# Sample key pages turned by 32x32 blocks on VectorE, their scores as small tiled products, and half of the prompt's probabilities scaled on ScalarE

## The chip, the cores and the metric

The kernel runs on one core of a Trainium2 chip. The metric is the device time of one execution in microseconds (us). Before the change it is 1500.03 us, the median of 3 runs from 1499.89 to 1501.37.

## The reference

The reference is one layer of a hybrid decoder for a prompt of 1024 tokens and 8 samples of 8 new tokens each. Projections, an indexer that picks 256 keys per query, a gated recurrence, gates and an output stage surround what matters here, softmax attention over the picked keys with 8 heads of 64:

```python
s = jnp.einsum('bthd,btkhd->bthk', q, k_sel) * (HEAD_DIM ** -0.5)
s = jnp.where(valid[:, :, None, :], s, -jnp.inf)
p = jax.nn.softmax(s, axis=-1)
return jnp.einsum('bthk,btkhd->bthd', p, v_sel)
```

The prompt attends to its own keys. Each sample attends to 2048 past tokens, which lie in 16 pages of 128 tokens in a paged cache (a page is 128 tokens by 512 key elements, 256 KB, found through a page table), and to its new tokens. The kernel does not gather: the picked set is a bias, 0 or very negative, that is added to the scores of all keys.

## The kernel before, in words

The kernel is one program with an instruction stream per engine (TensorE, VectorE, ScalarE, GpSimd, SyncE), tied together by semaphores. Each engine works strictly in the order of its stream. The stages are normalisation, projection and indexer (to 740 us), prompt and sample attention together (740 to 1027 us), the recurrence, the merge and the output. The change lies in the attention stage.

The order of that stage is written out by hand in a list, `plan`. Every engine walks through the same list and picks the entries that are its own. The prompt's part are 32 rounds, `att_pairs`, each one block of 128 queries (i, with i+1 key blocks of 128) for one pair of heads (k); long and short blocks alternate (7, 0, 7, 0, ..., then 6, 1, then 5, 2, then 4, 3). A round m has these entries:

- Q: the scores of both heads (line 1343), head by head in row halves of the array, into banks 0 and 1, and 2 and 3. It waits until both heads of the round before are through R.
- R: VectorE adds the bias and takes the minimum of the negated scores (line 2161). E: ScalarE's exponential and its sum (line 1866). N: VectorE's reciprocal and scaling (lines 2167 and 2169), for each head alone.
- T: TensorE turns the probabilities by 128x128 blocks (line 1364), one round later; the copies from PSUM are ring entries. A: the product with the values (line 1373), two rounds later.

The samples' part is `smp_plan`, which the function `some` spreads evenly over the rounds:

- K: one key page is turned by four 128x128 transposes on TensorE (line 1381); ScalarE and VectorE copy it from PSUM to `KTb` in turns (lines 1873 and 720). 128 pages.
- S: the scores of one sample for 512 keys: a bias matmul (line 1386) and four products, one per pair of heads, in column strips of 32 (line 1395), against a query spread with zeros (`Qz`). VectorE copies them with a minimum (line 723). A fifth chunk has the 64 new tokens.
- X: the exponential in two halves (line 1871, after a reduction on VectorE, line 2171). P: transposes of the probabilities (line 1404), V: products with the value pages (line 1417), M and O: scaling and the output rows.

K, S, P, O, T and A pass through a ring of PSUM banks: 4, 5 and 6, in short rounds 1 and 3 too. TensorE waits for the copy that empties a bank before it fills it again. SyncE's queue loads the key pages into 8 buffers, the first 6 early, and puts other loads and stores between them in its own order: the store of the prompt's values behind the eighth page, and the loads of `hk` and `hq` for the recurrence at the scores of the last four samples. GpSimd's queue loads the value pages into 14 buffers.

Of the kernel before, what the change touches and what calls it, by code (L numbers as in the profile page):

```python
# [22 lines left out]
ALU = mybir.AluOpType  # L23
# [3 lines left out]
P = 128  # L27
# [13 lines left out]
HH = 4  # L41
# [21 lines left out]
def hybrid_layer(nc, x_p, x_s, p_p, p_s, ck, cv, cki, st, pt, g_pre, g_post, w_in, lbl, hg_g, w_a, w_b, w_o,  # L63
                 w_pg, w_pp, y_p, y_s, k_p, v_p, ki_p, s_p, k_s, v_s, ki_s, s_s):
    with ExitStack() as ctx:
# [156 lines left out]
        NPP, PTC = 3, 2  # L222
        xf = at(Y)
# [8 lines left out]
        n_near = (Z - Y - 3 * SEQ - 2 * SEQ - 2 * HP * 512 - PTC * 512 - SK - P - 28) // AW  # L232
        near = [xf(AW) for _ in range(n_near)]
# [6 lines left out]
        assert 4 * NKP <= 4 * NPG and NVP >= 8 and NVP % 2 == 0  # L240
# [338 lines left out]
        smp_plan = []  # L579
        for b in range(BS + 1):  # L580
            for c in range(n_pch):
                if b < BS:
                    for g in range(4 * c, min(4 * c + 4, NPG)):
                        smp_plan += [("K", b, g)] + ([("X", b - 1, 1)] if b >= 1 and g == 1 else [])
                if (b, c) == (BS, 0):
                    smp_plan += [("X", b - 1, 1)]
                if c == 0 and b >= 2:
                    smp_plan += [("O", b - 2, 0)]
                smp_plan += [("P", b - 1, c)] if b >= 1 else []
                for x in ([c - 1] if c else []) + ([c] if c == n_pch - 1 else []):  # L590
                    smp_plan += ([("S", b, x)] if b < BS else []) + ([("V", b - 1, x)] if b >= 1 else [])
            smp_plan += ([("M", b - 1, 0)] if b >= 1 else []) + ([("X", b, 0)] if b < BS else [])
        smp_plan += [("O", BS - 1, 0)]
# [6 lines left out]
        n_smp = sum(e[0] not in "MX" for e in smp_plan)  # L600
        given = [0, 0]

        def some(share):

            given[0] += share
            while given[1] < len(smp_plan) and (sum(e[0] not in "MX" for e in smp_plan[:given[1] + 1])
                                                <= given[0] * n_smp / (8 * NM) or smp_plan[given[1]][0] in "MX"):
                plan.append(smp_plan[given[1]])
                given[1] += 1
# [1800 lines left out]
```

## Time and profile before

| | |
|---|---|
| Median of 3 runs | 1500.03 us |
| Profiled execution: span of its instructions, which is its own time | 1500.1 us |
| TensorE (PE) busy | 1444.8 us, 96% |
| VectorE (DVE) busy | 925.6 us, 62% |
| ScalarE (ACT) busy | 494.0 us, 33% |
| GpSimd (POOL) busy | 524.9 us, 35% |
| HBM traffic | 121 GB/s over the span |
| Mean granted TensorE clock | 0.989 |

PE is a matmul on TensorE, PEld a weight load, DVE VectorE, ACT ScalarE, POOL GpSimd, SPq and POOLq the DMA queues of SyncE and GpSimd. L1343 is line 1343 of the kernel. A product of 32-bit numbers stands as two matmul records, a transpose as one. Busy time of TensorE is modelled at its ends, since matmuls overlap. In a row, `x8` is the count of instructions that it merges. The shares over the whole span mix stages, so the stage between 740 and 1027 us has to be looked at by itself.

### The profile page before, as it was taken

Reading aid. Unit: us, or ns where it says so; the run is one execution under the profiler, and the core shown is the slowest. Engines: PE = TensorE matmul, PEld = TensorE weight load, DVE = VectorE, ACT = ScalarE, POOL = GpSimd, SP = SyncE. Lnnn points to the kernel's source line nnn. Section 1 sums busy time; section 2 is a strip of 40 time slices with the busy share of each in tenths; the row PEclk is TensorE's granted clock in tenths of the full one; section 3 lists DMA queues with packets and bytes.
Section 4 is the critical chain, followed back from the end, with each engine's and each line's share of the span. In section 5 each row is a group of like instructions: output and inputs, shape, how many; then the busy total and the mean of one; then the engine's idle time right before and its main releaser. Section 6 shows DMA issues by size and latency. Waiting matters only on the chain.

```text
span 1500.1 us, 28877 instructions
## 1 busy us (share of the span) xinstructions
PE 1444.8 (96%) x10644; PEld 1306.9 (87%) x10644; DVE 925.6 (62%) x1670; ACT 494.0 (33%) x916; POOL 524.9 (35%) x548
## 2 busy tenths in 40 slices
PE   8999999999999999999999999988989999998999
PEld 8988999999999999999867666667888998887897
DVE  5348632799999999700176666657984566138222
ACT  5336533122233111112256666662016312333010
POOL 6422252345533223626022222221553354225030
PEclk9999999999999999999999999999989999999999
DMA  7021242132333323121287788864025543223111
GB/s 233 1 85 46 64 132 80 45 102 73 102 118 131 102 73 130 57 71 60 73 299 251 262 289 280 288 215 165 2 86 168 177 149 104 83 79 102 46 36 43
DMA packets 116942, 183.67 MB, mean 122 GB/s; under 512 B 24961, under 2 KB 75202, under 8 KB 116802
## 3 DMA queue, kind: packets, MB, share of 16 engines
q1 hardware_dynamic: 100930, 146.16, 29.2%
q0 software_dynamic: 11264, 34.61, 6.9%
q8 instruction: 85, 1.39, 0.4%
q10 hardware_dynamic: 4608, 1.05, 0.3%
q14 instruction: 55, 0.45, 0.1%
HBM read 147.95 MB, written 33.83 MB: 121 GB/s over the span
## 4 chain that ended last, share of the span: by engine, by line
PE 84%; DVE 7%; ACT 3%; issue 3%; POOL 2%; DMA 0%; ACTq 0%; SPq 0%; DVEq 0%; POOLq 0%
PE PS L1161 32%; PE PS L1238 7%; PE PS L1589 4%; PE PS L1588 4%; PE PS L1587 4%; PE PS L1202 4%; PE PS L1168 3%; PE PS L1381 2%; PE PS L1343 2%; PE PS L1395 2%; PE PS L1373 2%; PE PS L1417 2%; PE PS L1364 2%; PE PS L1443 2%; ACT buf L1873 1%
## 5 line engine op out<-in xcount | busy, mean ns | idle before, releaser
L1161 PE MATMUL PS<-hn_hi,w_two 128*128 128x384 f32 (+1 forms) x1632 | 396.1, 326 | 0.0
L1161 PEld LDWEIGHTS PS<-hn_hi,w_two 128*128 128x128 f32 x1632 | 287.7, 188 | 0.0
L1161 PE MATMUL PS<-hn_lo,w_two 128*128 128x384 f32 (+1 forms) x816 | 266.2, 326 | 0.0
L2104 DVE TENSOR_SCALAR_CACHE_REDUCE buf<-buf,buf 128x384 f32<-128x384 f32 (+6 forms) x224 | 243.4, 1152 | 1.1
L983 POOL TENSOR_TENSOR w_two<-buf,w_two 128x512 fp32r<-128x512 f32 (+1 forms) x153 | 222.3, 1453 | 12.1
L977 POOL CAST w_two<-buf 128x2048 fp32r<-128x2048 f32 (+2 forms) x43 | 75.9, 1766 | 412.0 <-DMA buf<-in_w_in_dram 141.6
L744 POOL DMA_DIRECT2D buf<-in_cache_v_dram x128 | 72.7, 568 | 234.9 <-PE PS L1417 127.4
L1161 PEld LDWEIGHTS PS<-hn_lo,w_two 128*128 128x128 f32 x816 | 153.2, 188 | 0.0
L2161 DVE CUSTOM_DVE_ANT_0 buf<-PS,buf 128x1024 f32<-128x1024 f32 (+7 forms) x64 | 48.5, 758 | 144.6 <-PE PS L1343 109.4
L1873 ACT ACTIVATE buf<-PS 128x512 f32<-128x512 f32 (+4 forms) x200 | 101.6, 508 | 100.1 <-PE PS L1373 65.8
L1587 PE MATMUL PS<-w_two,mix_hi 128*128 128x256 f32 (+1 forms) x352 | 119.9, 341 | 7.1 <-POOL w_two L983 5.2
L1238 PE MATMUL PS<-hn_hi,w_two 128*128 128x384 f32 (+1 forms) x480 | 122.0, 332 | 0.0
L1589 PE MATMUL PS<-w_two,mix_lo 128*128 128x256 f32 (+1 forms) x352 | 119.2, 339 | 0.0
L1588 PE MATMUL PS<-w_two,mix_hi 128*128 128x256 f32 (+1 forms) x352 | 119.1, 338 | 0.0
L1238 PEld LDWEIGHTS PS<-hn_hi,w_two 128*128 128x128 f32 x480 | 85.1, 188 | 5.5
L1835 ACT ACTIVATE buf<-PS 128x768 f32<-128x768 f32 x22 | 17.9, 814 | 215.1 <-PE PS L1161 215.1
L1587 PEld LDWEIGHTS PS<-w_two,mix_hi 128*128 128x128 f32 x352 | 68.6, 195 | 14.8 <-issue 3.9
L1238 PE MATMUL PS<-hn_lo,w_two 128*128 128x384 f32 (+1 forms) x240 | 79.0, 329 | 0.0
L1588 PEld LDWEIGHTS PS<-w_two,mix_hi 128*128 128x128 f32 x352 | 68.1, 194 | 6.5
L1589 PEld LDWEIGHTS PS<-w_two,mix_lo 128*128 128x128 f32 x352 | 68.1, 193 | 6.4
L1381 PE MATMUL PS<-buf,buf 128*128 128x128 f32 x512 | 67.7, 275 | 2.3 <-ACT buf L1873 1.4
L1381 PEld LDWEIGHTS PS<-buf,buf 128*128 128x128 f32 x512 | 56.5, 141 | 10.0 <-issue 7.5
(308 smaller groups left out, 2810.1 us busy)
## 6 DMA issues: line engine op xcount, KB each, us to landing
buf<-in_cache_k_dram SPq DMA_DIRECT2D x128, 256.0 KB, 4.7
buf<-in_cache_v_dram POOLq DMA_DIRECT2D x128, 256.0 KB, 4.9
buf<-in_w_in_dram SPq DMA_DIRECT2D x26, 1024.0 KB, 6.0
gates_scratch<-buf SPq DMA_DIRECT2D x40, 544.0 KB, 3.0
buf<-gates_scratch SPq DMA_DIRECT2D x40, 544.0 KB, 4.8
buf<-in_x_prompt_dram SPq DMA_DIRECT2D x16, 512.0 KB, 4.6
out_dram<-buf SPq DMA_DIRECT2D x20, 256.0 KB, 2.2
out_dram<-buf SPq DMA_DIRECT2D x2, 2048.0 KB, 8.0
```

The costliest lines, as they stand in the source:

```text
L744: eng.dma_start(dst, cache[0][bass.ds(r, 1), :, :, :].rearrange("a p h d -> p (a h d)")).then_inc(s_, 16)
L977: run(nc.gpsimd.tensor_copy(hi, raw), s_)
L983: run(nc.gpsimd.tensor_tensor(lo[:, ks], raw[:, ks], hi[:, ks].bitcast(fp32), ALU.subtract), s_ if k + step < kc else sem("w_split"))
L1161: last = mm(ps[0:min(w, P), 512 * j:512 * j + tn], wt[:, k, P * half:min(w, P * half + P)], xt_[:, k, t0:t0 + tn], start=m == 0, stop=m == ...
L1202: last = mm(bank(job_bank[q])[0:min(w, P), 0:tn], wt[:, k, P * half:min(w, P * half + P)], xt_[:, k, t0:t0 + tn], start=m == 0, stop=m == ...
L1238: last = mm(bank(j)[:, 0:tn], wt[:, k, P * half:P * half + P], xt_[:, k, t0:t0 + tn], start=m == 0, stop=m == n_mm - 1)
L1381: last = tr(o[:, k, :], kpage[n % NKP][:, P * k:P * k + P], ident)
L1587: mm(o, x[0](k)[:, t], wt[0](k), start=start, stop=False)
L1588: mm(o, x[0](k)[:, t], wt[1](k), start=False, stop=False)
L1589: last = mm(o, x[1](k)[:, t], wt[0](k), start=False, stop=stop)
L1873: ring_copy(act, run, lambda o, i: A(o, i, ACT.Copy), e)
L2104: run(V.tensor_scalar(marks[j][0:r], v, t, None, op, ALU.add, accum_out=CN[0:r, j:j + 1]), ch, wait=j == NJ - 1)
```

## The change

K turns two pages at once on VectorE, by 32x32 blocks in place of 128x128, from the page buffers in SBUF to `KP` in SBUF. The 32 head elements of a block then lie in a row strip of 32 partitions together with 32 tokens of each page. The scores are 64 products per sample of 32 rows by 16 columns by 512 tokens: for each half of a head's elements and each head of a pair, four row strips (banks 0 to 3, each with a quarter of every page's tokens) times four column strips. They use the prompt's banks, so they stand in eight chosen rounds, in which the next Q waits for their copies. A new entry G has the new tokens' chunk, Z has VectorE's copies. The samples' other entries are spread between these rounds. N is one entry per round: one reciprocal for both heads, one scaling on VectorE and one on ScalarE. The ring has banks 4, 5 and 6 alone, and ScalarE empties it but for G. Key pages have five buffers of two pages, one pair loaded early, and are released by VectorE; value pages have 16 buffers. The loads of `hk` and `hq` follow all the samples' scores. Some semaphores are joined into one, with the same meaning. The core of the diff:

```diff
-        KTb = [xf(HP * 512).rearrange("p (k t) -> p k t", k=HP) for _ in range(2)]
+        KP = at(HN)(NPG * AW).rearrange("p (g w) -> p g w", g=NPG)
...
-        NKP, NEARLY = 8, 6
-        kpage = [xk(AW) for _ in range(2)] + [xv(AW) for _ in range(4)] + near[:NKP - NEARLY]
-        vpage = near[NKP - NEARLY:]
+        NPAIR_K = 5
+        kpair = [xk(2 * AW)] + near[:NPAIR_K - 1]
+        vpage = [two[:, AW * e:AW * e + AW] for two in near[NPAIR_K - 1:] for e in range(2)]
...
+        S_ROUNDS = [3, 7, 10, 14, 17, 21, 24, 28]
+
+        def smp_part(b):
+
+            keys = [("K", b, p_) for p_ in range(KPB)] if b < BS else []
+            if b == 0:
+                return keys
+            out = []
+            for c in range(n_pch + 1):
+                out += keys[c:c + 1]
+                out += [("P", b - 1, c)] if c < n_pch else []
+                out += [("V", b - 1, c - 1)] if c else []
+            return out + [("M", b - 1, 0)] + keys[n_pch + 1:] + [("O", b - 1, 0)]
...
+            m0, m1 = S_ROUNDS[b - 1] if b else -1, S_ROUNDS[b] if b < BS else NM + 1
+            return (3 if b else 0) + 8 * (m1 - m0 - 1) + (2 if b < BS else 0)
...
+            k = -(-len(smp_left) * share // share_left)
+            plan.extend(smp_left[:k])
...
+            plan += [("A", m - 2, 0)] if m >= 2 and behind_sample else []
             plan += [("Q", m, 0), ("R", 2 * m, 0)] if now else []
-            plan += [("A", m - 2, 0)] if m >= 2 else []
+            plan += [("A", m - 2, 0)] if m >= 2 and not behind_sample else []
...
             some(2)
+            if with_sample:
+                b = S_ROUNDS.index(m)
+                assert not smp_left and not share_left
+                plan += [("S", b, 0), ("G", b, 0)]
             plan += [("E", 2 * m, 0)] if now else []
...
-            plan += [("N", 2 * m, 0), ("N", 2 * m + 1, 0)] if now else []
+            plan += [("N", m, 0)] if now else []
+            if with_sample:
+                plan += [("Z", b, 0), ("X", b, 0), ("X", b, 1)]
+                smp_left, share_left = smp_part(b + 1), shares(b + 1)
             some(3)
...
-            for n in range(NEARLY):
-                page_load(sp, kpage[n], ck, 0, n, sem(f"kpage_load{n}"))
+            pair_load(0)
...
+            for n in range(1, BS * KPB):
+                if n >= NPAIR_K:
+                    sp.wait_ge(sem("kpages_turned"), n - NPAIR_K + 1)
+                pair_load(n)
+                if n == NPAIR_K - 1:
...
+            sp.wait_ge(sem("smp_scores"), 4 * BS)
+            for h in range(HH):
+                sp.dma_start(hk[:, h, :], gates_d[slab["hk"] + h]).then_inc(sem("hg_rows"), 16)
+                sp.dma_start(hq[:, h, :], gates_d[slab["hq"] + h]).then_inc(sem("hg_rows"), 16)
...
-            pool.wait_ge(sem("ring2_full"), ring_no["K", 0, 7] + 1)
+            pool.wait_ge(sem("kpages_turned"), 4)
...
+                if m - 1 in S_ROUNDS:
+                    pe.wait_ge(sem("smp_kept"), 4 * S_ROUNDS.index(m - 1) + 4)
...
+                elif kind == "S":
+                    pe.wait_ge(sem("att_max"), 2 * S_ROUNDS[b] + 2)
+                    for a_ in range(4):
+                        mm(bank(a_).rearrange("p (g i) -> p g i", g=NPG),
+                           sel_b[:, b, :, :, :].rearrange("p k h q -> p (k h q)"), by_group(mb_s, a_),
+                           start=True, stop=False, skip_group_check=True)
+                    pe.wait_ge(sem("kpages_turned"), KPB * (b + 1))
...
+                    for h in range(2):
+                        for u in range(2):
+                            for a_ in range(4):
+                                rows = slice(32 * a_, 32 * a_ + 32)
+                                for k in range(HP):
+                                    d0 = P * k + HD * h + 32 * u
+                                    last = mm(bank(a_)[32 * k:32 * k + 16].rearrange("p (g i) -> p g i", g=NPG),
+                                              Qr[rows, b, k, h, u, :, :].rearrange("p x q -> p (x q)"),
+                                              KP[rows, :, d0:d0 + 32], start=False, stop=True, skip_group_check=True)
+                                if (h, u) == (1, 1):
+                                    last.then_inc(sem("smp_scores"), 1)
...
+                elif kind == "N":
+                    nk, n = P * (att_pairs[b][0] + 1), 2 * b + 1
+                    act.wait_ge(sem("att_inverse"), b + 1)
+                    p_ = Pp[n % NPP][:, 0:nk]
+                    run(A(p_, p_, ACT.Copy, scale=rinv[:, n % 4:n % 4 + 1]), sem("att_scaled"))
...
+                elif kind == "K":
+                    n = KPB * b + x
+                    dve.wait_ge(sem(f"kpage_load{n % NPAIR_K}"), 32 * (n // NPAIR_K + 1))
+                    if b >= 1 and x == 0:
+                        dve.wait_ge(sem("smp_scores"), 4 * b)
+                    run(V.transpose(KP[:, 2 * x:2 * x + 2, :].rearrange("p g w -> p (g w)"), kpair[n % NPAIR_K]),
+                        sem("kpages_turned"))
+                elif kind == "Z":
+                    for a_ in range(4):
+                        dve.wait_ge(sem("smp_scores"), 4 * b + a_ + 1)
+                        run(V.tensor_scalar(by_group(Psm, a_), bank(a_).rearrange("p (g i) -> p g i", g=NPG), -1.0,
+                                            HUGE, ALU.mult, ALU.min, accum_out=smx[:, a_:a_ + 1]), sem("smp_kept"))
+                    ring_copy(dve, run, V.tensor_copy, ("G", b, 0))
```

## Rows read from the trace of the kernel before

**Rows 1.** The page's 40 slices of the span, busy tenths and granted clock.

```profile
PE   8999999999999999999999999988989999998999
PEclk9999999999999999999999999999989999999999
```

**Rows 2.** Windows of the stage: length, busy us and counts, granted clock, DMA share, GB/s.

```profile
740.80:1027.00 286.20, 270.64 (x3168) 188.93 (x3168) 189.07 (x475) 178.76 (x361) 72.74 (x128) 0.99 0.77 262
740.80:770.00 29.20, 27.02 (x211) 16.39 (x211) 21.54 (x49) 17.28 (x32) 7.57 (x14) 1.00 1.00 358
```

**Rows 3.** Groups by line, 738 to 1028 us, TensorE: busy us, mean ns | idle before.

```profile
L1381 PE MATMUL PS<-buf,buf 128*128 128x128 f32 x512 | 67.7, 275 | 2.3 <-ACT buf L1873 1.4 <-DVE buf L2161 0.6
L1386 PE MATMUL PS<-buf,buf 128*128 128x512 bf16 (+1 forms) x40 | 13.8, 345 | 0.5 <-DVE buf L720 0.5
```

**Rows 4.** The same view of VectorE and ScalarE.

```profile
L1873 ACT ACTIVATE buf<-PS 128x512 f32<-128x512 f32 (+4 forms) x200 | 101.6, 508 | 100.1 <-PE PS L1373 65.8 <-PE PS L1381 15.2 <-PE PS L1404 8.4
L1866 ACT ACTIVATE buf<-buf,buf 128x1024 f32<-128x1024 f32 (+7 forms) x64 | 49.7, 776 | 2.1
L2161 DVE CUSTOM_DVE_ANT_0 buf<-PS,buf 128x1024 f32<-128x1024 f32 (+7 forms) x64 | 48.5, 758 | 144.6 <-PE PS L1343 109.4 <-PE PS L1364 15.5 <-issue 12.5
L720 DVE COPY buf<-PS 128x512 f32<-128x512 f32 x64 | 44.2, 691 | 12.0 <-PE PS L1381 8.3 <-PE PS L1364 1.6
L2169 DVE TENSOR_SCALAR buf<-buf,buf 128x1024 f32<-128x1024 f32 (+7 forms) x64 | 33.3, 521 | 2.2
L733 DVE COPY buf<-PS 128x512 f32<-128x512 f32 (+3 forms) x32 | 15.7, 491 | 18.6 <-PE PS L1364 18.1
```

**Rows 5.** Timeline, TensorE, 781 to 796 us: start us, length us, instructions merged.

```profile
781.45 1.09 PE L1381 MATMUL PS<-buf,buf 128*128 128x128 f32 x8
...
784.11 1.06 PE L1395 MATMUL PS<-buf,buf 128*32 128x512 f32 x8
...
793.17 1.99 PE L1343 MATMUL PS<-buf,buf 64*128 64x512 f32 x8
```

**Rows 6.** Timeline, VectorE and ScalarE, 761 to 767 and 801 to 803 us.

```profile
761.89 1.23 DVE L2161 CUSTOM_DVE_ANT_0 buf<-PS,buf 128x1024 f32<-128x1024 f32 x1 [1.00 <-PE PS L1364]
...
765.42 0.69 DVE L723 TENSOR_SCALAR_CACHE_REDUCE buf<-PS 128x512 f32<-128x512 f32 x1 [0.77 <-PE PS L1395]
...
766.16 0.22 DVE L723 TENSOR_SCALAR_CACHE_REDUCE buf<-PS 128x64 f32<-128x64 f32 x1
...
766.42 0.16 DVE L2171 TENSOR_REDUCE buf<-buf 128x1 f32<-128x5 f32 x1
...
801.23 1.18 ACT L1871 ACTIVATE buf<-buf,buf 128x1056 f32<-128x1056 f32 x1 [0.62 <-DVE buf L2171]
801.36 0.75 DVE L2169 TENSOR_SCALAR buf<-buf,buf 128x1024 f32<-128x1024 f32 x1
...
802.53 0.60 ACT L1873 ACTIVATE buf<-PS 128x512 f32<-128x512 f32 x1
```

**Rows 7.** The page's DMA issues, then GpSimd's first and fourteenth value page in the timeline.

```profile
buf<-in_cache_k_dram SPq DMA_DIRECT2D x128, 256.0 KB, 4.7
...
buf<-gates_scratch SPq DMA_DIRECT2D x40, 544.0 KB, 4.8
...
out_dram<-buf SPq DMA_DIRECT2D x2, 2048.0 KB, 8.0
...
750.49 0.59 POOL L744 DMA_DIRECT2D buf<-in_cache_v_dram  x1 [43.99 <-PE PS L1364]
...
765.73 0.54 POOL L744 DMA_DIRECT2D buf<-in_cache_v_dram  x1 [0.61 <-issue]
```

**Rows 8.** Windows around two idle stretches of TensorE; columns as in rows 2.

```profile
1010.60:1014.00 3.40, 3.40 (x36) 1.95 (x36) 0.00 (x0) 0.50 (x1) 0.94 (x2) 0.50 0.98 385
1145.60:1148.00 2.40, 0.02 (x1) 0.02 (x1) 0.00 (x0) 2.19 (x4) 0.94 (x1) 1.00 1.01 261
1148.00:1155.00 7.00, 5.88 (x23) 4.20 (x24) 0.00 (x0) 5.78 (x6) 6.23 (x6) 1.00 0.71 211
```

More of the change, by code:

```diff
@@ L599, in hybrid_layer, with shares @@
         plan = []
-        n_smp = sum(e[0] not in "MX" for e in smp_plan)
-        given = [0, 0]
-        def some(share):
[L605 to L609, printed above, removed]
+        smp_left, share_left = smp_part(0), 0
+        def shares(b):
+            m0, m1 = S_ROUNDS[b - 1] if b else -1, S_ROUNDS[b] if b < BS else NM + 1
+            return (3 if b else 0) + 8 * (m1 - m0 - 1) + (2 if b < BS else 0)
+        share_left = shares(0)
+        def some(share):
+            nonlocal share_left
+            k = -(-len(smp_left) * share // share_left)
+            plan.extend(smp_left[:k])
+            del smp_left[:k]
+            share_left -= share
         for m in range(NM + 2):
-            now = m < NM
+            now, with_sample, behind_sample = m < NM, m in S_ROUNDS, m - 1 in S_ROUNDS
+            plan += [("A", m - 2, 0)] if m >= 2 and behind_sample else []
             plan += [("Q", m, 0), ("R", 2 * m, 0)] if now else []
-            plan += [("A", m - 2, 0)] if m >= 2 else []
+            plan += [("A", m - 2, 0)] if m >= 2 and not behind_sample else []
             before = 1 <= m <= NM
@@ L850, in _, with pair_load @@
                 sp.dma_start(gates_d[slab[kind] + blk], gb[g % NGB]).then_inc(sem(f"gate_stored{g % NGB}"), 16)
+            def pair_load(n):
+                for e in range(2):
+                    page_load(sp, kpair[n % NPAIR_K][:, AW * e:AW * e + AW], ck, n // KPB, 2 * (n % KPB) + e,
+                              sem(f"kpage_load{n % NPAIR_K}"))
             units_to(SPLIT)
@@ L1422, in _ @@
                     mm(ring2(e)[:, 0:HP * TS], outm, row_of, start=True, stop=True).then_inc(sem("ring2_full"), 1)
-            for e in latest.values():
+            for e in ring_list[-len(RINGS):]:
                 pe.wait_ge(*ring_kept(e))
@@ L2145, in _ @@
                 dve.wait_ge(*freed(n))
+            run(V.memset(Qr, 0.0), ch)
+            for h in range(2):
+                for u in range(2):
+                    r0 = 64 * h + 32 * u
+                    src = qT[r0:r0 + 32, :, SEQ:NT].rearrange("p k (b q) -> p b k q", b=BS)
+                    for a_ in range(4):
+                        run(V.tensor_copy(Qr[32 * a_:32 * a_ + 32, :, :, h, u, h, :], src), ch)
             run(V.memset(Qz, 0.0), ch)
@@ L2178, in _ @@
                                                op1=ALU.mult), sem("smp_outm"))
-                elif e in ring_no and keeper(e) == "dve":
-                    ring_copy(dve, run, V.tensor_copy, e)
             def decays(l):
```

157 lines of the change are left out of this document (49 added, 108 removed).

## The prediction

> **What bounds the kernel now.** I read the page's slices first. TensorE is at 8 or 9 tenths in every one of the 40 slices, and its clock is granted in full almost throughout [rows 1]. The change touches only the stage in which prompt and sample attention run together, from the first score matmul at 740.8 us to 1027 us. The windows of that stretch show 270.6 us of TensorE in 286.2, VectorE 189.1, ScalarE 178.8 and DMA at 262 GB/s [rows 2]. So TensorE is the bound of the stage and two other engines are at two thirds: what leaves TensorE shortens the stage until something else ends last. The rows by line then say what the leaving part is: 512 page transposes, 67.7 us [rows 3].
>
> **The change, part by part.**
> **Page transposes leave TensorE.** 512 instructions, 67.7 us of the stage. A full group of eight takes 1.09 us [rows 5], so 512 are worth at most 64 x 1.09 = 70. I take 68 us as the gross gain.
>
> **Score products of the samples.** Before, 32 chunks of 512 keys each take one group of eight records in 1.06 us: four column strips side by side, each in two passes [rows 5]. A score group of the prompt, two row halves side by side, takes four passes in 1.99 us. The difference gives one pass of 512 columns: (1.99 - 1.06) / 2 = 0.465 us, and 0.13 us on top of a group. After, a sample has 64 products, 16 for each 32-element slice of the head dimension, on 16 places of the array (four row strips by four column strips). If the 16 run side by side, a sample takes 4 slices x 2 passes x 0.465 + 0.13 = 3.85 us, eight samples 31 us, against 32 x 1.06 = 34 before. The bias matmuls (40, 13.8 us [rows 3]) and the fifth chunk stay. I take nothing for this part. That four column strips and that two row strips overlap is shown; that the 4 x 4 grid does is not. Bounds: 31 us for eight samples, or 8 x (32 x 0.465 + 0.13) = 120 us if only four run at once as in the old group. The Trainium skill (TensorE: Matmul & The Clock Gate, Part 3) gives 10.6 times, not 16, for a 4 x 4 grid; by that the products would cost 16 / 10.6 x 31 = 47 us and the sum below would come out 16 us later, an estimate that no row here tests.
>
> **VectorE.** It loses its share of the page copies (44.2 us), the second halves of the prompt's probability copies (15.7) and half of the scaling (33.3 / 2 = 16.7): 77 us [rows 4]. It gains 64 transposes of 128x1024. None stands in the trace. The nearest rows of that size are the scaling in SBUF, 0.75 us, and the bias-and-minimum from PSUM, 1.22 [rows 6]. I take 1.22, since a block transpose is no plain elementwise pass: 78 us, with 48 and 156 (twice as long) as ends. The engine stays near 190 us, under the bound unless the upper end holds.
>
> **ScalarE.** It loses 64 page copies of 512 columns and gains the 32 scalings (at the mean 0.776 of its exponentials, the same lengths: 24.8 us) and 32 copies from VectorE (some 14). At 0.60 us for a copy of 512 [rows 6], that is -38 + 39 [rows 4]. No cost; the cover is its idle third. The ring of banks also shrinks from five in the short rounds to three, and ScalarE alone empties it; without that idle third each group of transposes on TensorE would wait for a copy.
>
> **First new wait: the start.** All eight page pairs of sample 0 must be turned before its products in round 3, and VectorE's order has them in rounds 0 and 1, ahead of the row minima of round 2. Only one pair is loaded early now, where six pages were. The other seven pairs (3.7 MB) are issued from about 740 us on, the 2 MB store of the prompt's values lies on SP's queue between the fourth and the fifth of them, and GpSimd's value pages, 256 KB each 1.17 us from about 750 us on (14 issues from 750.49 to 765.73), take their part [rows 7]. Bandwidth in the first 29 us was 358 GB/s at a DMA share of 1.00 [rows 2]. The first 2.1 MB take 5.9 us at that rate and land by about 748; the remaining 3.8 MB, at some 60% of the rate against the value pages, take until about 764 (if these win all they ask for, 771). Then follow the last transpose, two row minima of 1.2, exponential, scaling and transposes of round 2: some 6 us. The products of sample 0 begin near 770. Up to there TensorE has only the attention of rounds 0 to 3: two long score groups (4.0), three sets of eight transposes (3.3), one value product about as long as a score group (2.0), and the short rounds (1): 10 us. Idle: 29 - 10 = 19 us, between 14 and 27.
>
> **Second new wait: each sample's turn.** The products go into banks 0 to 3, the prompt's own. On TensorE's order stand, behind them, the new-token chunk, one set of transposes, and then the first transposes of the sample's probabilities, which wait for: four copies with minimum from PSUM (0.74 us from start to start), the fifth (0.26), the reduction (0.16), the exponential of one half with the reading of its sum (1.30 up to ScalarE's next start) and three handovers of some 0.1: 5.0 us [rows 6]. TensorE has about 1.3 us of work for that time (eight transposes at most, 1.09, and the short chunk). It waits 3.7 us, and queued behind the wait are the next value product and the next round's scores, so VectorE and ScalarE run dry as well. Eight samples: 30 us. Below: VectorE's copies could start before the last strip ends (2 us each, 16 in all). Above: 5 each, 40.
>
> **The clock.** After a wait TensorE is sometimes granted 0.50, the 1.2 GHz level: for the 3.4 us from 1010.6; but 1.00, the 2.4 GHz level, from 1148 on, right behind 2.4 idle us [rows 8]. Eight waits of near 4 us could cost nothing, or half of 3.4 each (14 us); much of such a stretch falls into the wait. I take 4 us.
>
> **Moved loads.** The eight loads of 544 KB for the stage behind were spread over the last four samples and now follow the last products, with all page loads ahead of them on SP. That is 4.4 MB, 12 us at 358 GB/s; some 25 us of the stage (four rounds and the last sample's values) lie behind. No cost; without that cover up to 12 us at the end. Value pages now wait for the fourth turned pair instead of the eighth page: the same moment within a few us. The query spread for the new tiles is built on VectorE while it idles before 740.8 us (its waits for the first scores are 109.4 us [rows 4]). No cost.
>
> **Sum.** 68 - 19 - 30 - 4 = 15 us off the profiled execution's span of 1500.1 us, which equals the median of the runs, 1500.03: 1485.
>
> **The rivals.**
> **A. The waits hide better.** If value pages leave more bandwidth and copies overlap with products, the start costs 14 and the turns 30 - 16 = 14: 68 - 28 = 40 us, 1460. For it: behind the first 29 us the stage's mean of 262 GB/s left room. Against: the program order of TensorE behind the products is fixed.
> **B. The grid does not run 16 at once (slower).** The price is 0.465 us for each further pass per slice. At eight at once a sample takes 8 x 0.465 = 3.7 us more, 30 in all: 1515, less what VectorE's copies hide. At four at once, 89 more, less 16 hidden: 1558. It decides from 15 / 8 = 1.9 us more a sample, which is four more passes: fewer than about eleven at once. For it: no row has more than four products in flight. Against: strips of either kind overlap fully in [rows 5]. By the skill's 10.6 the time would be 1501, at that very point.
> **C. The gain is used up by the waits.** Start 27, turns 40, clock 14: 81 against 68, that is 1513; at values midway to these (23, 35, 9) it is 1499, no change. TensorE and VectorE are then both near their limits in each period of four rounds, and either can hold up the other.
> **D. Transposes on VectorE at twice the price**, 156 us: VectorE would need 190 + 78 = 268 us, and 4 idle at each turn make 300 against the 286 of now: about 1514.
>
> **How the numbers follow.** My case has a chance of 0.43, A 0.17, B 0.17, C 0.18, D 0.05. A change under 0.2%, 3 us, can't be told from none here. Below 1497 lie A and nearly all of mine (0.58 together); within 3 us a little of mine, B's mildest form and the middle of C (0.12); above, the rest of B and C, and D (0.30). The range 1458 to 1520 holds mine, A, C, D and the milder half of B; my case's own range is 1472 to 1497.
>
> **What would show it.** Right: no page transposes on TensorE; the products of a sample as some 128 records in about 3.9 us; VectorE transposes near 1.2 us; an idle TensorE of about 3.7 us eight times, ended by ScalarE's exponential; the first products near 770. Wrong: products of 7 us or more a sample (B), transposes of 2 us or more (D), a first turn before 762 (A), or TensorE waiting for VectorE in rounds without a sample (C).

## The result, and the profile after

The forecast was 1485 us, faster, in a range of 1458 to 1520. The changed kernel takes **1544.9 us** (median of 4 runs, 1543.53 to 1551.43) against 1500.7 us (4 runs, 1499.89 to 1502.27): 1.0303 of before, 95% interval 1.0289 to 1.0318. It is slower, and outside the range.

| Profiled execution | before | after |
|---|---|---|
| Span, us | 1500.1 | 1543.6 |
| TensorE busy, us | 1444.8 | 1420.7 |
| VectorE busy, us | 925.6 | 928.0 |
| ScalarE busy, us | 494.0 | 495.7 |
| Mean granted TensorE clock | 0.989 | 0.964 |

The line numbers shifted: Q is now line 1341, R 2175, E 1868, N 2181 and 2183 (VectorE) and 1874 (ScalarE), T 1360, A 1369, the samples' bias products 1375, their score products 1387, Z 2194, X 1878, P 1406, V 1419, O 1424, K 2189, ScalarE's ring copies 1880.

The page's slices of after, to be held against [rows 1]: the slices before and behind the stage have hardly moved, but in those of the stage TensorE has lost one or two tenths (in the first of them five), and its clock is no longer granted in full.

```profile
PE   8999999999999999999488878788979999998999
PEclk9999999999999999999788889988999999999999
```

The windows of after; columns as in [rows 2], each with the granted clock behind the five engines. The last line is the whole stage.

```profile
740.80:773.80 33.00, 13.28 (x82) 8.94 (x78) 18.36 (x30) 14.38 (x26) 8.63 (x16) 0.69 0.98 346
...
811.00:847.00 36.00, 29.49 (x400) 18.30 (x402) 19.33 (x43) 18.90 (x39) 6.27 (x11) 0.81 0.52 181
...
991.00:1027.00 36.00, 27.82 (x401) 17.42 (x403) 22.75 (x45) 20.99 (x44) 8.67 (x16) 0.91 0.68 224
...
739.60:1070.50 330.90, 249.22 (x3425) 159.60 (x3425) 185.79 (x371) 180.74 (x369) 70.17 (x128) 0.86 0.67 230
```

The stage takes 330.9 us where it took 286.3 (740.8 to 1027.2 us in the trace of before, with 270.6 busy); the 473.1 us behind it were 472.9. So all of the 44.6 us lie in the stage. TensorE is busy for 249.2 us and idle for 81.7, where 15.7 were idle. And the clock of the stage is 0.86. Laying TensorE's records over the stretches with a granted clock of 0.50 (the 1.2 GHz level) gives 68.8 us of busy time there, against 3.4 before. About half of such time would not be there at the 2.4 GHz level. So each busy time parts into **work at full clock** (busy less half of what ran at 0.50) and **clock** (that half):

| us of the stage | before | after | difference |
|---|---|---|---|
| Work at full clock | 268.9 | 214.8 | -54.1 |
| Clock | 1.7 | 34.4 | +32.7 |
| Idle | 15.7 | 81.7 | +66.0 |
| Stage | 286.3 | 330.9 | +44.6 |

Half is slightly too much: the 32 products of the timeline below take 3.68 us at the one level and 1.97 at the other, so 46% of the slow time is the clock's. With that, some 2 us of after's 34.4 would stand under work.

Groups by line of after, 738 to 1075 us; they answer to [rows 3, 4]:

```profile
L2189 DVE STREAM_TRANSPOSE buf<-buf 128x1024 f32<-128x1024 f32 x64 | 79.7, 1246 | 11.4 <-DMA buf<-in_cache_k_dram 9.3
...
L1360 PE MATMUL PS<-buf,buf 128*128 128x128 f32 x288 | 51.0, 314 | 15.6 <-DVE buf L2183 14.4 <-ACT buf L1880 1.2
...
L1341 PE MATMUL PS<-buf,buf 64*128 64x512 f32 (+3 forms) x192 | 43.5, 559 | 9.1 <-DVE buf L2175 7.9 <-issue 1.2
L1387 PE MATMUL PS<-buf,buf 32*16 32x512 f32 x1024 | 41.0, 683 | 0.0
...
L1406 PE MATMUL PS<-buf,buf 128*128 128x128 f32 (+1 forms) x136 | 25.7, 313 | 29.3 <-ACT buf L1878 29.1 <-ACT buf L1880 0.2
L1874 ACT ACTIVATE buf<-buf,buf 128x1024 f32<-128x1024 f32 (+7 forms) x32 | 24.8, 775 | 17.5 <-DVE buf L2181 16.6
...
L1375 PE MATMUL PS<-buf,buf 128*128 128x512 bf16 x32 | 10.9, 474 | 13.7 <-DVE buf L2175 13.7
...
L1424 PE MATMUL PS<-buf,buf 128*128 128x32 f32 x16 | 3.1, 274 | 7.2 <-DVE buf L2204 7.2
```

The page transposes are gone from TensorE, and VectorE's new ones take 1.246 us each. The right-hand column is the story: before, none of TensorE's groups waited for more than 6 us. The longest was P's, in the same view of before:

```profile
L1404 PE MATMUL PS<-buf,buf 128*128 128x128 f32 (+1 forms) x136 | 22.2, 279 | 5.8 <-ACT buf L1873 4.6 <-ACT buf L1871 1.1
```

Now P waits 29 us for the samples' exponentials (foreseen). Of the other four, Q (9.1) and T (15.6) wait mostly in the start (foreseen as well): all of Q's 7.9 us for VectorE and 10.5 of T's 14.4 lie ahead of 770 us. The bias products' 13.7 and O's 7.2 were not foreseen.

The first turn of a sample in the timeline of after, with a group of the same form ahead of it at full clock and two groups behind:

```profile
755.00 1.97 PE L1369 MATMUL PS<-buf,buf 128*64 128x128 f32 x32
...
773.88 1.89 PE L1375 MATMUL PS<-buf,buf 128*128 128x512 bf16 x4 [0.53 <-DVE buf L2175]
...
775.70 5.23 PE L1387 MATMUL PS<-buf,buf 32*16 32x512 f32 x128
...
784.32 1.18 ACT L1878 ACTIVATE buf<-buf,buf 128x1056 f32<-128x1056 f32 x1 [0.66 <-DVE buf L2198]
...
785.64 1.12 PE L1406 MATMUL PS<-buf,buf 128*128 128x128 f32 x4 [3.30 <-ACT buf L1878]
...
786.69 3.68 PE L1369 MATMUL PS<-buf,buf 128*64 128x128 f32 x32
...
813.41 1.97 PE L1360 MATMUL PS<-buf,buf 128*128 128x128 f32 x8 [1.96 <-DVE buf L2183]
...
890.64 4.41 PE L1387 MATMUL PS<-buf,buf 32*16 32x512 f32 x128
```

The wait of 3.30 us is the one that the forecast gave as 3.7. But the value product right behind it takes 3.68 us; the same 32 products took 1.97 at 755.00. Eight transposes at 813.41, behind another wait, take 1.97 where eight took 1.09 in [rows 5]. Of the stage's 91.7 us at 0.50 TensorE works in 68.8: most of the slow clock falls not into the waits but into the work behind them.

### The profile page after: what moved, and what is told of

Its sections match the earlier page's. It is cut to its first block, busy times and chain, and to the rows that moved or that the text cites. A ratio compares the mean times of both kernels' runs of the same rounds, so it can differ in the third digit from the quotient of the medians.

```text
span 1543.6 us, 29080 instructions
## 1 busy us (share of the span) xinstructions
PE 1420.7 (92%) x10900; PEld 1274.8 (83%) x10900; DVE 928.0 (60%) x1583; ACT 495.7 (32%) x924; POOL 524.9 (34%) x548
## 3 DMA queue, kind: packets, MB, share of 16 engines
q1 hardware_dynamic: 100930, 146.16, 28.3%
## 4 chain that ended last, share of the span: by engine, by line
PE 79%; DVE 10%; issue 4%; ACT 3%; POOL 2%; DMA 1%; SPq 0%; ACTq 0%; DVEq 0%; POOLq 0%
PE PS L1160 31%; PE PS L1237 7%; PE PS L1591 4%; PE PS L1590 4%; PE PS L1589 4%; PE PS L1201 3%; PE PS L1167 3%; PE PS L1387 3%; PE PS L1369 2%; DVE buf L2189 2%; PE PS L1445 2%; PE PS L1341 2%; PE PS L1360 2%; PE PS L1419 1%; POOL w_two L982 1%
## 5 line engine op out<-in xcount | busy, mean ns | idle before, releaser
L1880 ACT ACTIVATE buf<-PS 128x512 f32<-128x512 f32 (+5 forms) x176 | 78.8, 448 | 111.4 <-PE PS L1360 71.1
L2189 DVE STREAM_TRANSPOSE buf<-buf 128x1024 f32<-128x1024 f32 x64 | 79.7, 1246 | 11.4 <-DMA buf<-in_cache_k_dram 9.3
L1589 PEld LDWEIGHTS PS<-w_two,mix_hi 128*128 128x128 f32 x352 | 68.3, 194 | 14.8 <-issue 3.9
L1360 PE MATMUL PS<-buf,buf 128*128 128x128 f32 x288 | 51.0, 314 | 15.6 <-DVE buf L2183 14.4
```

What stands on the lines that cost most here:

```text
L1360: last = tr(o[:, P * (j - 4 * x):P * (j - 4 * x) + P], Pp[b % NPP][:, P * j:P * j + P], ident)
L1589: mm(o, x[0](k)[:, t], wt[0](k), start=start, stop=False)
L1880: ring_copy(act, run, lambda o, i: A(o, i, ACT.Copy), e)
L2189: run(V.transpose(KP[:, 2 * x:2 * x + 2, :].rearrange("p g w -> p (g w)"), kpair[n % NPAIR_K]), sem("kpages_turned"))
```

## The experiments

Three theories stood against each other. **The clock** is a cost of its own, paid in busy time behind the waits. **The turns**: the eight waits for the exponential, and what they hold up, are the cost. **The buffers**: three probability buffers and the moved scaling make VectorE and ScalarE late for the next round, so TensorE waits ahead of the samples' products. The table has every kernel's stage, parted as above, from its one profiled execution; products added as filler count as idle time. The ratios, with their intervals, set all runs of a kernel against before's runs of the same batch, whose medians are 1500.6 to 1502.9 us. A profiled execution can stand some 8 us from its kernel's median (those of e4, e5, e6, e8, e9 and e10 are the shortest of their kernel's runs, that of e2 the longest), so verdicts go by the ratios.

| Kernel | us, median | Ratio, 95% interval | Stage | Work | Clock | Idle |
|---|---|---|---|---|---|---|
| after | 1544.9 | 1.0303 [1.0289, 1.0318] | 330.9 | 214.8 | 34.4 | 81.7 |
| e1 | 1530.5 | 1.0193 [1.0150, 1.0237] | 311.5 | 216.8 | 10.4 | 84.3 |
| e2 | 1524.2 | 1.0138 [1.0086, 1.0191] | 314.5 | 215.0 | 31.1 | 68.3 |
| e3 | 1553.9 | 1.0354 [1.0311, 1.0397] | 333.4 | 214.1 | 37.9 | 81.5 |
| e4 | 1541.9 | 1.0273 [1.0231, 1.0315] | 319.2 | 214.9 | 29.8 | 74.6 |
| e5 | 1507.3 | 1.0051 [1.0031, 1.0071] | 291.3 | 216.7 | 15.6 | 58.9 |
| e6 | 1525.7 | 1.0173 [1.0157, 1.0190] | 300.2 | 218.7 | 6.1 | 75.4 |
| e7 | 1505.7 | 1.0044 [1.0026, 1.0062] | 290.2 | 216.2 | 14.5 | 59.6 |
| e8 | 1538.4 | 1.0254 [1.0237, 1.0271] | 325.6 | 213.3 | 40.5 | 71.9 |
| e9 | 1494.9 | 0.9962 [0.9947, 0.9977] | 275.1 | 216.4 | 11.1 | 47.6 |
| e10 | 1489.0 | 0.9937 [0.9913, 0.9962] | 274.9 | 216.2 | 11.8 | 46.8 |
| e11 | 1511.4 | 1.0078 [1.0053, 1.0104] | 297.4 | 263.5 | 4.3 | 29.7 |
| e12 | 1489.1 | 0.9920 [0.9892, 0.9948] | 272.8 | 215.3 | 12.5 | 45.1 |

The column of work is a test of the parting itself: over twelve orders of the same TensorE work (all but e11, which keeps the page transposes) it stays within 213 to 219 us, while the busy time that it is taken from runs from 225 to 254. It is lowest where most work is slow (e8) and highest where least is (e6), as it must be if half is slightly too much.

**e1: unread products in the waits.** TensorE gets 16-bit products whose results nothing reads: 8 ahead of the samples' bias products, 14 ahead of the first transposes of their probabilities.

```diff
+            def filler(n):
+                for _ in range(n):
+                    mm(bank(7)[:, P:512], sel_b[:, 0, :, :, :].rearrange("p k h q -> p (k h q)"), mb_s[:, 0:384],
+                       start=False, stop=False, skip_group_check=True)
...
                 elif kind == "S":
+                    filler(8)
                     pe.wait_ge(sem("att_max"), 2 * S_ROUNDS[b] + 2)
...
+                    if x == 0:
+                        filler(14)
                     if x in (0, 2):
                         pe.wait_ge(sem("smp_exp"), 2 * b + 1 + x // 2)
```

> The changed kernel with products that nobody reads (128x128 by 384 columns, 16 bit) put into TensorE's order where it waits: 8 before a sample's bias products, 14 before the first transposes of the sample's probabilities. They lie in idle time at 0.16 us each. Theory 1 (the half clock costs about half of the 69 us that TensorE is busy at it, 34 us): time at 0.50 in the stage falls from 96 us to under 50, and the kernel takes 1515 to 1528 us. Theory 2 (the waits alone cost, the clock little): 1540 to 1550, with whatever clock.

The ratio fell from 1.0303 to 1.0193; the median, 1530.5 us, lies 2.5 us above the range of theory 1 and well under that of theory 2. The timeline of this kernel at the same place shows how: the filler stands where the wait was, and the value product behind it is back at 1.97 us.

```profile
779.18 2.44 PE L1349 MATMUL PS<-buf,buf 128*128 128x384 bf16 x14
782.64 0.66 PE L1415 MATMUL PS<-buf,buf 128*128 128x128 f32 x4 [1.02 <-ACT buf L1887]
783.22 1.97 PE L1375 MATMUL PS<-buf,buf 128*64 128x128 f32 x32
```

Time without the kernel's own products is nearly as before the edit (84.3 against 81.7 us), and the clock's cost falls from 34.4 to 10.4. The waits are no shorter; the work behind them is faster, and the stage is 19.4 us shorter. The whole execution gained less, 15.0 us: behind the stage, where nothing was changed, it took 480.1 us against 473.1, with 26.5 us of TensorE's work at 0.50 against 13.5. So the clock is a cost of its own, of 24 us here by the parting, and most of the rest of the loss is idle time.

**e2: the turns covered.** The samples' list begins with two key pairs, so that the first P comes two places later, behind more of the next round's work.

```diff
-            out = []
+            out = keys[:2]
             for c in range(n_pch + 1):
-                out += keys[c:c + 1]
+                out += keys[c + 2:c + 3]
                 out += [("P", b - 1, c)] if c < n_pch else []
                 out += [("V", b - 1, c - 1)] if c else []
-            return out + [("M", b - 1, 0)] + keys[n_pch + 1:] + [("O", b - 1, 0)]
+            return out + [("M", b - 1, 0), ("O", b - 1, 0)]
```

> The changed kernel with the sample's first probability transposes moved behind the next round's scores in the written order (two key pairs of the next sample go first), for seven of eight samples. The wait for the exponential, 29 us in eight, should fall under 10 us. Theory 1 (waits cost twice, by themselves and by the clock behind them): 25 to 35 us faster than the changed kernel, 1510 to 1520. Theory 2 (waits cost themselves alone): 15 to 20 faster, 1525 to 1530. A third, that the work so moved only waits somewhere else: within 5 us of 1545.

Groups by line of this kernel: the wait ahead of P went from 29.3 to 9.3 us, but the value product and O wait longer than in after (12.9 against 5.6, 10.8 against 7.2).

```profile
L1369 PE MATMUL PS<-buf,buf 128*64 128x128 f32 x576 | 45.5, 310 | 12.9 <-DVE buf L721 7.1 <-ACT buf L1880 5.7
...
L1406 PE MATMUL PS<-buf,buf 128*128 128x128 f32 (+1 forms) x136 | 24.2, 311 | 9.3 <-ACT buf L1880 5.5 <-ACT buf L1878 3.7
...
L1424 PE MATMUL PS<-buf,buf 128*128 128x32 f32 x16 | 3.2, 283 | 10.8 <-DVE buf L2204 10.8
```

Of 20 us of waits removed, 13.4 us of idle time are left as a gain. The clock hardly moved (34.4 to 31.1). The median, 1524.2, lies just under the range for waits that cost themselves alone and above the one for waits that cost twice.

**e3: scaling back on VectorE**, head by head as before the change, in the changed kernel.

```diff
-            plan += [("N", m, 0)] if now else []
+            plan += [("N", 2 * m, 0), ("N", 2 * m + 1, 0)] if now else []
```

> The changed kernel with one part undone: both heads' probabilities scaled on VectorE again, each head for itself as soon as its own exponential is through. If the joint entry makes the first head's transposes late (14 us of TensorE's waits are for that scaling, and 14 more before the samples' products hang on it): 10 to 25 us faster, 1520 to 1535. If VectorE's load is what counts, 17 us more of it: 5 to 20 us slower, 1550 to 1565.

1.0354 against 1.0303: nothing is won, and the intervals barely overlap on the slow side. The time lies in the range that was given for VectorE's load, but the profile does not bear that cause out: of the 8.6 us by which the execution is longer only 2.5 lie in the stage. Behind it, where nothing was changed, it took 479.4 us against 473.1, with 29.4 us of TensorE's work at 0.50 against 13.5. With the order of after, the move to ScalarE is not what costs.

**e4: four probability buffers.**

```diff
-        NPP, PTC = 3, 2
+        NPP, PTC = 4, 2
```

> The changed kernel with four buffers for the prompt's probabilities in place of three (and 14 value page buffers in place of 16). The second head's minimum then need not wait for the transposes of the round before. If that chain (scaling, transposes, minimum, sample's products) makes the 14 us of waits before the products: those fall under 5 us and the kernel is 10 to 25 us faster, 1520 to 1535. If not: within 5 us of 1545.

```profile
L1375 PE MATMUL PS<-buf,buf 128*128 128x512 bf16 x32 | 10.6, 464 | 10.4 <-DVE buf L2175 10.4
```

This group by line shows the wait ahead of the bias products at 10.4 us, from 13.7. The missing fourth buffer was a quarter of that wait, not its cause alone: the wait did not fall under 5 us, and the ratio (1.0273) is not to be told from after's.

**e5: late turns and four buffers together** (the edits of e2 and e4).

> The changed kernel with the late transposes of the samples' probabilities and the four buffers together. If each takes away a wait of its own (20 and 3 us by their medians, 16 and 12 by their stages): stage near 303 us, kernel 1515 to 1522. If both only shift the same slack: like the late transposes alone, 1522 to 1528. The half clock should stay near 80 us in the stage, since the waits get shorter but not rare.

This kernel's stage in the windows, and its bias products in the groups by line:

```profile
736.90:1028.10 291.20, 232.32 (x3424) 151.38 (x3424) 185.79 (x371) 180.77 (x369) 69.59 (x128) 0.92 0.75 261
```

```profile
L1375 PE MATMUL PS<-buf,buf 128*128 128x512 bf16 x32 | 9.6, 430 | 1.3 <-DVE buf L2175 1.3
```

1.0051: the median, 1507.3, lies under both expected ranges. By their ratios e2 gave 0.0165 and e4 0.0030; together they give 0.0252. The excess of 0.0057 is not told from noise, since the four intervals leave it uncertain by some 0.007. The wait ahead of the bias products is gone (1.3 us), and with the waits the clock's cost fell by more than half (34.4 to 15.6 us), where e2 and e4 alone took off 3.3 and 4.6. The mean granted clock over all runs agrees: 0.963 in after, 0.970 and 0.964 in e2 and e4, 0.976 here. I had expected the clock to stay as it was, and that was wrong: with both waits shorter, the clock paid as well.

**e6: e5 with filler**, 8 ahead of the bias products, 6 ahead of the first P, and 20 ahead of the probabilities' transposes of the first three rounds.

```diff
                     if x == 0:
+                        if b in (0, 2, 4):
+                            filler(20)
                         pe.wait_ge(sem("att_scaled" if b % 2 else "att_normed"), b // 2 + 1)
```

> The kernel of both, with unread products in TensorE's waits again: 8 before a sample's bias products, 6 before its first probability transposes, and 20 before the first transposes of rounds 0 to 2. If the clock's loss is a term of its own, its time at 0.50 falls from about 80 to under 40 us and the kernel is 12 to 20 us under the one without: 1498 to 1508. If shorter waits have taken the clock's loss away already: no change.

A miss: 1.0173, worse than e5. The clock's cost falls by 9.5 us as meant (15.6 to 6.1), but idle time with filler rises by 16.5. Of this, 6.9 us lie ahead of the first sample's products, where the three sets of 20 stand; they begin 38.6 us after the stage's start, e5's after 36.1. So part of that filler probably stood in front of work that could have begun. The other 9.6 us were not traced.

**e7: e5, filler 8 and 6, and another start.** The first sample's turn moves from round 3 to 5, its pages are spread evenly up to there, and the store of the prompt's values goes behind the eighth key pair.

```diff
-        S_ROUNDS = [3, 7, 10, 14, 17, 21, 24, 28]
+        S_ROUNDS = [5, 8, 11, 14, 17, 21, 24, 28]
...
             k = -(-len(smp_left) * share // share_left)
+            if m <= S_ROUNDS[0]:
+                k = (2 * len(smp_left) * share + share_left) // (2 * share_left)
...
-                if n == NPAIR_K - 1:
+                if n == KPB - 1:
```

> Late transposes, four buffers and the unread products in the samples' turns, with the first sample's products moved from round 3 to round 5 (the next from 7 and 10 to 8 and 11), its key pages turned evenly over these rounds and the store of the prompt's values behind the eighth pair. TensorE's idle time up to the first sample products (20 us now) should fall under 10, two more rounds being there to fill it: 1490 to 1502. If the key pages were not what holds the start, no more than the kernel with the filler: 1500 to 1510.

1.0044, no better than e5, in the range for a start that the key pages do not hold. But idle time up to the first sample's products did fall, from 19.2 to 12.9 us (not under 10). Either that brings nothing or the filler gave it back again; e8 and e9 bear on the two.

**e8: the new start alone**, on the changed kernel.

> The changed kernel with the start alone changed: first products in round 5, the pages of sample 0 turned evenly, the store of the values later. If the start costs 20 idle us and the clock behind them: 10 to 20 us faster than the changed kernel, 1525 to 1535. If the page loads only move the wait: within 5 us of 1545.

1.0254 from 1.0303, some 7 us, about half of what I had expected. Idle time fell by 9.8 us, 7.5 of them ahead of the first sample's products, and the clock's cost rose by 6.1: part of the time moved from waiting into slow work.

**e9: e5 with the new start and no filler**; the last sample's transposes move behind the next round's work too.

```diff
-            return (3 if b else 0) + 8 * (m1 - m0 - 1) + (2 if b < BS else 0)
+            return (3 if 0 < b < BS else 0) + 8 * (m1 - m0 - 1) + (2 if b < BS else 0)
...
-            some(3)
+            if m != S_ROUNDS[-1]:
+                some(3)
```

> Late transposes, four buffers and the changed start, without unread products, and with the last sample's transposes moved as well. If short waits alone keep the clock up (the time at 0.50 fell from 92 to 47 us in the stage with the first two), the unread products only cost their own time now: 1492 to 1502, stage under 287 us. If the unread products were what the seventh run gained by: 1505 to 1515.

0.9962: faster than the kernel before by 0.4%, over 12 runs, and in the expected range. Against e7 idle time fell by 12.0 us and the clock's cost by 3.4; by the ratios, e9 gained 12 us. So the filler probably cost more than it gave in that order, but the last sample's move is in this run too, and no run has it apart.

**e10: e9 with both scalings on VectorE** (the edit of e3).

> The same with both heads scaled on VectorE again, each by itself. If the move of the scaling to ScalarE pays once the waits are short (17 us off VectorE, which then holds up the rounds): 3 to 12 us slower than the run without this edit. If the joint entry costs as much as it gives: within 3 us.

0.9937: by the medians 6 us faster than e9, which neither case had, but the intervals overlap and the stages are equal (274.9 and 275.1 us). The split of the scaling pays nothing here either. Timeline of this kernel at a turn, and the stage's window:

```profile
801.66 1.04 PE L1378 MATMUL PS<-buf,buf 128*128 128x512 bf16 x4
802.63 4.41 PE L1390 MATMUL PS<-buf,buf 32*16 32x512 f32 x128
...
808.16 0.44 PE L1372 MATMUL PS<-buf,buf 128*64 128x128 f32 x4 [0.47 <-ACT buf L1878]
```

```profile
737.20:1012.10 274.90, 228.05 (x3425) 149.93 (x3425) 207.61 (x435) 156.05 (x337) 69.97 (x128) 0.95 0.80 277
```

At this turn the bias products do not wait (3.2 us in all eight), the 128 records take 4.41 us, and the short work behind waits half a microsecond. Against before: work -52.7, clock +10.1, idle +31.1, together -11.5 us.

**e11: the scaling's move alone**, in the kernel before, where TensorE still does the page transposes.

```diff
+                elif kind == "N" and b % 2:
+                    nk = P * (att_steps[b][0] + 1)
+                    act.wait_ge(sem("att_inverse"), b // 2 + 1)
+                    p_ = Pp[b % NPP][:, 0:nk]
+                    run(A(p_, p_, ACT.Copy, scale=rinv[:, b % 4:b % 4 + 1]), sem("att_scaled"))
...
+                    if b % 2:
+                        continue
                     p_ = Pp[b % NPP][:, 0:nk]
```

> The kernel before with the second part alone: the second head's probabilities scaled on ScalarE, VectorE keeps a reciprocal per head; the page transposes stay on TensorE. TensorE is busy in 271 of the 286 us of that stage, so moving work between two engines with idle time should change nothing: within 3 us of the kernel before.

1.0078, some 11 us slower, where I had counted nothing. Groups by line of this kernel; the last line is O's group in before:

```profile
L733 DVE COPY buf<-PS 128x512 f32<-128x512 f32 (+3 forms) x32 | 15.7, 491 | 28.3 <-PE PS L1364 28.1
...
L1422 PE MATMUL PS<-buf,buf 128*128 128x32 f32 x16 | 3.1, 276 | 10.4 <-ACT buf L1878 9.3 <-DVE buf L2184 1.1
...
L1422 PE MATMUL PS<-buf,buf 128*128 128x32 f32 x16 | 3.1, 276 | 4.0 <-ACT buf L1873 2.9 <-DVE buf L2177 1.1
```

VectorE waits 28.3 us ahead of its copies of the probabilities, 18.6 in [rows 4]; the samples' output rows on TensorE wait 10.4 us, 9.3 of them for ScalarE's ring copies, 4.0 and 2.9 before. ScalarE has its idle third, but not at the moment when a copy is due: up to 1.15 us of scaling stands in front. The timeline of e11 shows it ahead of one output row, and the last line the same row in before:

```profile
805.90 1.15 ACT L1872 ACTIVATE buf<-buf,buf 128x1024 f32<-128x1024 f32 x1
807.08 1.18 ACT L1876 ACTIVATE buf<-buf,buf 128x1056 f32<-128x1056 f32 x1
...
808.38 1.53 ACT L1878 ACTIVATE buf<-PS 128x512 f32<-128x512 f32 x3
809.12 0.38 PE L1422 MATMUL PS<-buf,buf 128*128 128x32 f32 x2 [2.05 <-ACT buf L1878]
...
805.20 0.38 PE L1422 MATMUL PS<-buf,buf 128*128 128x32 f32 x2 [0.66 <-ACT buf L1873]
```

The scaling (L1872) pushes back the second half of the sample's exponential (L1876), and this the copies (L1878); the wait is 1.39 us longer. (This trace has 3139 of TensorE's 3168 records of [rows 2], so its work reads too low and its idle time too high by the time of the 29.)

**e12: e10 with the next round's scores ahead of the value product** behind a sample.

```diff
-            plan += [("A", m - 2, 0)] if m >= 2 and behind_sample else []
             plan += [("Q", m, 0), ("R", 2 * m, 0)] if now else []
-            plan += [("A", m - 2, 0)] if m >= 2 and not behind_sample else []
+            plan += [("A", m - 2, 0)] if m >= 2 else []
```

> The kernel of the tenth run with one more piece of the change undone: behind a sample the next round's scores come before the value product of two rounds back, as in other rounds. TensorE still waits 12 us in all for ScalarE's copies ahead of these value products. If the scores can run in that wait: 3 to 8 us faster, 1481 to 1486. If they only wait for VectorE's copies of the sample's scores in its place: within 3 us of 1489.

0.9920, with an interval over e10's: no difference that these runs can tell. Groups by line, A and Q of e10 and then Q and A of this kernel:

```profile
L1372 PE MATMUL PS<-buf,buf 128*64 128x128 f32 x576 | 40.5, 286 | 16.8 <-ACT buf L1878 10.7 <-DVE buf L724 5.8
L1344 PE MATMUL PS<-buf,buf 64*128 64x512 f32 (+3 forms) x190 | 39.8, 522 | 6.6 <-DVE buf L2173 3.7 <-DVE buf L2192 2.8
...
L1343 PE MATMUL PS<-buf,buf 64*128 64x512 f32 (+3 forms) x192 | 40.6, 525 | 19.3 <-DVE buf L2191 14.4 <-DVE buf L2172 3.7 <-issue 1.2
L1371 PE MATMUL PS<-buf,buf 128*64 128x128 f32 x576 | 39.3, 281 | 7.3 <-ACT buf L1877 7.0
```

The value product waits 9.5 us less, and the scores wait 11.6 us longer for VectorE's copies of the sample's scores (14.4 us for L2191, where e10 has 2.8 for the same line, its L2192): the second of the two cases. The order of these two moves the wait and does not end it.

## Why the prediction was wrong

**Page transposes, 68 us: too much by 7 to 14.** The step read a group's duration (1.09 us) as what its removal is worth. These two lines of before's timeline show that records overlap at their ends:

```profile
787.70 1.47 PE L1381 MATMUL PS<-buf,buf 128*128 128x128 f32 x12
789.01 1.04 PE L1364 MATMUL PS<-buf,buf 128*128 128x128 f32 x8
```

Twelve transposes take 1.31 us from their start to the next group's, 0.109 each; 512 would be 55.9. Counted record by record, each up to the start of the next one, the 512 come to 61.1 us. Without their records the stage's busy time in the trace of before is shorter by 54.0. The 54.1 us that the work lost are a net figure: counted record by record and at full clock, the samples' score products and new-token chunks take 36.2 us where they took 31.6, and the bias products 8.6 where they took 11.0.

**Score products: nearly right.** The grid overlaps almost as forecast: 128 records in 4.41 us at full clock, 3.85 forecast, and the first passes on all 16 places start within 0.1 us. Eight samples at that price take 35.3 us against 34 before. This refutes rival B, and by the sum's own rule (31 us for 16 side by side) the grid is worth 16 x 31 / 35.3 = 14 places. The Trainium skill (TensorE: Matmul & The Clock Gate, Part 3) has 10.6 times for a 4 x 4 grid. The trace does not agree: that would be 47 us in the forecast's sum, and the measurement decides.

**VectorE: right.** 79.7 us for the transposes, 78 forecast; the engine stays at 186 us. Rival D is refuted.

**ScalarE, "no cost": wrong by its cover.** Its sum came out (180.7 us of 178.8), but e11 prices the moved scalings at some 11 us where TensorE is the bound. In the changed order undoing the move leaves the stage within 3 us (e3, and e10 against e9). So an idle third was no cover in e11, where the moments are fixed; what the move costs in after itself is not shown.

**The start, 19 us: right in size and, for the most part, in cause**, 33.00 - 13.28 = 19.7 us of idle time up to 773.8. These are all of VectorE's waits for key pages in after, 9.3 us:

```profile
757.97 1.25 DVE L2189 STREAM_TRANSPOSE buf<-buf 128x1024 f32<-128x1024 f32 x1 [5.15 <-DMA buf<-in_cache_k_dram]
...
761.28 1.25 DVE L2189 STREAM_TRANSPOSE buf<-buf 128x1024 f32<-128x1024 f32 x1 [2.06 <-DMA buf<-in_cache_k_dram]
...
765.15 1.25 DVE L2189 STREAM_TRANSPOSE buf<-buf 128x1024 f32<-128x1024 f32 x1 [2.10 <-DMA buf<-in_cache_k_dram]
```

The last pages come near 765, 764 forecast. Behind these turns VectorE's order has the scaling and the minima for which TensorE waits 6.1 and 5.2 us. Its other long wait, 4.3 us up to 749.1, is for a scaling behind the exponentials of round 0 and three page turns (3.8 us), not for pages. The products began at 775.7, not near 770: with the clock at 0.69 TensorE's own 10 us became 13.3.

**The turns, 30 us: right**, 29.1 us in eight, ended by the exponential as said.

**Waits that the forecast did not have: 17 us** (66.0 less 19 and 30). They are TensorE waiting for VectorE elsewhere: ahead of the bias products (13.7, where 0.5 were) and of O (7.2, where 4.0 were). The forecast asked what is queued behind the samples' wait on TensorE and stopped there. It did not follow that VectorE's and ScalarE's work, late by one turn, meets the next turn four rounds on with three probability buffers between them. That buffers and turns share the wait ahead of the bias products is shown by e4 (10.4), e2 (7.0) and e5, where both are changed (1.3). For O's wait (10.8 in e2, 4.0 in e4, 5.4 in e5) the cause stays open.

**The clock, 4 us: the step that failed most.** It took 32.7. The step read [rows 8] as two cases, a slow stretch of 3.4 us or none, and supposed that much of such a stretch falls into the wait; even rival C's upper value, 14, was less than half. After eight turns, the start and the unforeseen waits, 68.8 us of work ran at 0.50. e1 shows it apart: nearly the same waits, 24 us less clock. e8 shows it the other way round: fewer waits, more of the work slow. The Trainium skill (TensorE: Matmul & The Clock Gate, Part 1, on HAM oscillation) describes a kernel whose loop waits and works in turns and pays half of its throttled time. The trace nearly agrees: by the 32 products of 3.68 and 1.97 us it is 46%, some 32 of the 34.4 us. The forecast should have weighed this as a rival.

**Rivals.** The result lies nearest to C, the gain used up by waits, but start and turns were below C's values; clock, smaller gain and unforeseen waits made the difference. In sum: -54.1 + 19.7 + 29.1 + 17.2 + 32.7 = 44.6 us.

**Moved loads: no sign of a cost.** The time behind the stage is unchanged (473.1 against 472.9).

What stays open: the 31 us of idle time that e10 has beyond before (11.4 us of its 46.8 lie ahead of the first sample's products; the largest wait behind them is the value product's 12.0, which e12 only moved), and what part the scaling move has in after's slow rounds, since e3 undid it without a gain.

## What to carry to other kernels

Work taken off the engine that sets the end is worth less than its recorded duration where records overlap (54 to 61 of 68 us here), and only as long as no wait takes its place; put the new wait's latency behind independent work before counting the gain (here the same change with a later turn, four buffers and a later start went from 1.030 to 0.996 of before). Price the clock by the work that would run behind the waits, not by the waits, and price it anew when waits are removed together (e5's clock cost fell by 18.8 us, those of e2 and e4 by 3.3 and 4.6). An engine with idle time on average is no free place for work whose moment is fixed.

## What the runs showed of the hardware

TensorE's clock fell with waits of mostly 1 to 4 us, at the start up to 6, spread over a stage: 0.86 as a mean over 331 us. Products that nothing reads, put into such waits, brought the mean to 0.94 in this line of e1's windows.

```profile
737.00:1048.50 311.50, 257.66 (x3600) 163.61 (x3600) 185.81 (x371) 180.74 (x369) 69.68 (x128) 0.94 0.71 244
```

Sixteen products on 16 places of the array start together, but of a sample's 64 only the first sixteen do: at full clock the 64 take 4.41 us, 15% over the forecast's eight passes end to end (3.85). A block transpose of 128x1024 on VectorE costs 1.246 us, about the price of the bias-and-minimum from PSUM (1.23 in [rows 6]), though it reads and writes SBUF.
